# RWKV-7 recurrence in 64-token chunks, both directions in one pass, with all block inverses on GpSimd

### What does this kernel compute?

```python
def wkv7_scan(s0, r, w, k, v, kk, a, reverse):
    def step(s, inp):
        rt, wt, kt, vt, kkt, at = inp
        sa = jnp.einsum('bhvk,bhk->bhv', s, -kkt)
        s = s * wt[:, :, None, :] + sa[..., None] * (kkt * at)[:, :, None, :] + vt[..., None] * kt[:, :, None, :]
        return s, jnp.einsum('bhvk,bhk->bhv', s, rt)
    ...
    s_fin, ys = lax.scan(step, s0, xs, reverse=reverse)

for dirn in range(2):
    ...
    s_fin, yd = wkv7_scan(s_init[:, dirn], r, decay, k_eff, v, kk, a, dirn == 1)
    ...
y = outs[0] + outs[1]          # then a group norm per head, a bonus, a gate, and the product with w_o
```

### What does the change do?

The windows become chunks of 64 tokens (ten a pass), and every product is one of 64x64 in a quadrant of TensorE, chosen by head and chunk parity. Forward and backward pass of a pair are interleaved in one program. Inside a chunk the 32x32 block inverses come from GpSimd for all pairs, each batch with a transposed copy, and a 64x64 inverse is put together from them (`below`, `inverse`), so the solve is one product with it (`solved`). The state passes through eight steps per direction; VectorE scales the forward state, ScalarE the backward one. The masking is a multiplication in place of a predicated copy, and the group norm's centring is one product with a matrix, its reciprocal taken on 10 columns. Core of the diff:

```diff
+SW = 64
+SN = T // SW
+SL = LAT // SW
+SIDE = (slice(0, SW), slice(SW, 2 * SW))
...
+                def store_inverses(i):
+
+                    sp.wait_ge(inv_pool, i + 1)
+                    n, q = batch(inv_d, i).shape[0], INV_PAIRS[i][2]
+                    for to, buf in ((inv_d, inv_x), (invt_d, inv_a)):
+                        sp.dma_start(batch(to, i), buf[i][0:n, 0:q, :, :].rearrange("p q r c -> p (q r c)")
+                                     ).then_inc(x_inv_stored, 16)
+                    sp.wait_ge(x_inv_stored, 32 * (i + 1))
...
+                def load_inverted(m, d):
+
+                    sp.dma_start(xd[d][:, :, :], inv_v[2 * m + d]).then_inc(xc_landed[d], 16)
...
+                    sp.wait_ge(y_done, m + 1)
+                    if m == 0:
+                        store_inverses(1)
+                        load_blocks(2, KD)
+                    for d in range(2):
+                        load_inverted(m + 1, d)
+                    if m == 2:
+                        store_inverses(2)
+                        load_blocks(3, KD)
+                    if m == 4:
+                        store_inverses(3)
...
+                pool.tensor_copy(blocks_in, x.rearrange("p q r c -> p q c r")).then_inc(inv_pool, 1)
...
-            pool.wait_ge(prep_ready, 2 * KD)
-            pool.memset(at_[:, :, :, :, :], 0.0)
-            pool.memset(dt_[:, :, :], 0.0)
-            pool.wait_ge(blk_stored[0], 16 * KD)
-            pool.memset(sb_[:, :, :], 0.0).then_inc(zeroed, 1)
+            pool.wait_ge(prep_ready, 16)
+            invert(0)
+            pool.wait_ge(x_inv_stored, 32)
+            for d in range(2):
+                pool.memset(tt[d][:, :, :], 0.0)
+                pool.memset(gp[d][:, :, :], 0.0)
+            pool.drain()
+            for d in range(2):
+                for p in range(2):
+                    last = slice(SW * p + 32, SW * p + SW)
+                    op = pool.tensor_copy(gp[d][last, :, 32:SW], ident[last, last].unsqueeze(1).to_broadcast([32, SN, 32]))
+                    if d and p:
+                        op.then_inc(presets_made, 1)
+                    pool.drain()
             for i in range(1, 4):
                 invert(i)
...
+                def quad(out, lhs, rhs, row, col, start=True, stop=True):
+
+                    return pe.matmul(out, lhs, rhs, start=start, stop=stop, tile_position=(SW * row, SW * col),
+                                     skip_group_check=True)
...
+                def triangles(d, g):
+
+                    n, base = 3 * d + g, 2 * ((3 * d + g) % 2)
+                    if n == 0:
+                        settled(b3_landed[0], 48 * (m + 1))
+                    if n == 3:
+                        settled(b3_landed[1], 48 * (m + 1))
+                    if n >= 2:
+                        settled(tri_ready, 6 * m + n - 1)
+                    for w in range(2 * g, min(2 * g + 2, NW)):
+                        for c in range(2):
+                            for p in range(2):
+                                s = slice(w * P + SW * p, w * P + SW * p + SW)
+                                for h in range(2):
+                                    out = banks[SIDE[p], base + h, 256 * (w % 2) + P * c:256 * (w % 2) + P * c + P]
+                                    mm = quad(out.rearrange("p (c n) -> p c n", c=2), bk[d][SIDE[h], 1 - c, s],
+                                              ar[d][SIDE[h], :, s], h, p)
+                    mm.then_inc(tri_done, 1)
...
+                def below(d):
+
+                    settled(xc_landed[d], 64 * (m + 1))
+                    settled(tri_ready, 6 * m + 3 * d + 3)
+                    settled(tok_ready, SN * m + SN - 1 + d)
+                    for w in range(NW):
+                        for h in range(2):
+                            n = 2 * w + h
+                            for p in range(2):
+                                quad(banks[SIDE[p], 4 + d, 32 * n:32 * n + 32], at_[d][SIDE[p], w, h, 2, :],
+                                     xd[d][SIDE[p], n, :], p, p)
...
+                def inverse(d):
+
+                    settled(tri_ready, 6 * m + 6)
+                    settled(solve_read, 8 * m + 2 * d + 1)
+                    for n in range(SN):
+                        for p in range(2):
+                            mm = quad(banks[SIDE[p], 2 + d, 32 * n:32 * n + 32], gp[d][SIDE[p], n, :],
+                                      xt_[d][SIDE[p], n, :], p, p)
+                    mm.then_inc(solve_done, 1)
...
+                def solved(d):
+
+                    settled(solve_read, 8 * m + 5 + d)
                     for w in range(NW):
-                        n = NW * kind + w
-                        bank = pu[:, (n + 2) % 4 // 2, n % 2, :]
-                        if n < 4:
-                            pe.wait_ge(tri_ready, NW * q + 4 + n // 2)
-                        if kind == 1 and w == 0:
-                            pe.wait_ge(tok_ready, NW * q + NW)
-                        if 4 <= n < 19:
-                            pe.wait_ge(pair_act, 3 * NW * q + n - 3)
-                        if n >= 19:
-                            pe.wait_ge(pair_dve, 3 * NW * q + n - 18)
+                        bank = (d, d, 4 + d, 4 + d, 2 + d)[w]
                         for h in range(2):
-                            if kind == 0:
-                                out, lhs, rhs_ = bank[:, h * P:(h + 1) * P], at_[:, w, h, 0, :], dt_[:, 2 * w + h, :]
-                            elif kind == 1:
-                                out, lhs, rhs_ = bank[:, h * HS:(h + 1) * HS], at_[:, w, h, 1, :], tok[:, w, 2, h * HS:(h + 1) * HS]
-                            else:
-                                cs = slice(w == ctx, 2)
-                                out = bank[:, 0:2 * P].rearrange("p (c h n) -> p c h n", c=2, h=2)[:, cs, h, :]
-                                lhs = dt_[:, 2 * w + h, :] if kind == 2 else gt[:, w, h, :]
-                                rhs_ = (rhs if kind == 2 else rp if kind == 3 else zz)[:, w, cs, h, :]
-                            mm = pe.matmul(out, lhs, rhs_, start=True, stop=True, skip_group_check=True)
-                        mm.then_inc(pair_done, 1)
-
-                def values(w):
+                            at = 256 * (w % 2) + P * h
+                            for p in range(2):
+                                mm = quad(banks[SIDE[p], bank, at:at + P].rearrange("p (c n) -> p c n", c=2),
+                                          tt[d][SIDE[p], 2 * w + h, :], tr[d][SIDE[p], w, h, 0:2, :], p, p)
...
+                def passes(d):
+
+                    settled(solve_read, 8 * m + 7 + d)
+                    settled(z_dve, 2 * m + d + 1)
+                    if d == 0 and norm:
...
+                def values(d):
+
+                    for w in range(NW):
+                        for c, (lhs, kind) in enumerate(((4, 1), (0, 3))):
+                            for p in range(2):
+                                to, b = natural(d, w, p)
+                                for h in range(2):
+                                    quad(banks[SIDE[h], 4 + b, SW * to:SW * to + SW], tr[d][SIDE[p], w, h, lhs, :],
+                                         at_[d][SIDE[p], w, h, kind, :], p, h, start=(d + w + c == 0), stop=False)
...
+                def moved(d, i, p, j):
 
                     for h in range(2):
-                        r = slice(64 * h, 64 * h + 64)
-                        pe.matmul(y_of(w)[r], tok[:, w, 2, r], at_[:, w, h, 2, :], start=(w % 4 == 0), stop=False,
-                                  skip_group_check=True)
+                        mm = quad(banks[SIDE[h], d + 2 * p, SW * j:SW * j + SW], mt[d][SIDE[h], p, j, :],
+                                  sb_[d][SIDE[h], i, :], h, h, start=False)
+                    mm.then_inc(s_done[d], 1)
...
+                below(0)
+                keyed(0)
+                below(1)
+                keyed(1)
+                inverse(0)
+                inverse(1)
+                solved(0)
+                solved(1)
+                passes(0)
+                inputs(0)
+                passes(1)
+                inputs(1)
+                first_step(0)
+                first_step(1)
+                values(0)
+                queries(0)
+                step(0, 1)
+                step(1, 1)
+                settled(qt_ready, 2 * m + 1)
+                values(1)
+                queries(1)
+                step(0, 2)
+                step(1, 2)
+                settled(qt_ready, 2 * m + 2)
+                for i in range(3, SL):
+                    for d in range(2):
+                        for n in ((SL, 0, 1, 2) if i == 3 else (i - 1,)):
+                            seen(d, n)
+                        if i < SL - 1:
+                            step(d, i)
+                for d in range(2):
+                    settled(s_ready[d], (SL + 1) * m + SL + 1)
...
+                    def kept(d, g):
+
```

(219 more changed lines are left out.)

571 lines of the change are left out of this document (248 added, 323 removed).

### What did one profiled run look like?

The page is one execution under the profiler, slowest core; times in us unless marked ns, Lnnn a source line. Parts: engine busy times, 40 slices in busy tenths (PEclk is TensorE's granted clock), DMA queues, the critical chain, the costliest instruction groups (busy, mean ns, idle before and its releaser), DMA issues.

```text
span 3736.1 us, 67641 instructions
## 1 busy us (share of the span) xinstructions
PE 3474.7 (93%) x25106; PEld 3209.7 (86%) x25106; DVE 2017.0 (54%) x3516; ACT 1337.4 (36%) x2306; POOL 1392.3 (37%) x708
## 2 busy tenths in 40 slices
PE   6899999999999998985789999999999899999998
PEld 3789999998899987974688888889998776889997
DVE  7643774564346458569666766435644554431113
ACT  3343224414422245367233332442224323442223
POOL 0454334545643345310671000564335400564334
PEclk9999999999999998986899999999999999999999
DMA  7544554433445443356312111445444300343223
GB/s 270 158 124 147 191 197 141 126 90 113 132 162 185 146 130 114 127 187 219 107 57 61 59 54 30 123 133 176 165 157 123 100 23 1 112 131 90 73 75 119
DMA packets 174289, 460.37 MB, mean 123 GB/s; under 512 B 56892, under 2 KB 66556, under 8 KB 173116
## 3 DMA queue, kind: packets, MB, share of 16 engines
q1 hardware_dynamic: 145596, 438.46, 37.2%
q10 hardware_dynamic: 28512, 19.45, 1.6%
HBM read 419.41 MB, written 38.44 MB: 123 GB/s over the span
## 4 chain that ended last, share of the span: by engine, by line
issue 69%; POOL 16%; PE 6%; POOLq 5%; ACT 1%; DMA 1%; DVE 1%; ACTq 0%; DVEq 0%; SPq 0%
POOL ws L728 16%; POOLq L765 2%; POOLq L760 2%; PE banks L808 2%; PE banks L829 1%; PE banks L813 1%; PE banks L1138 1%; PE banks L839 0%; POOLq L736 0%; PE banks L1108 0%; PE banks L1161 0%; DMA inv_d<-inv_x 0%; DMA wr<-in_w_slabs 0%; DMA l<-in_l 0%; ACT L2043 0%
## 5 line engine op out<-in xcount | busy, mean ns | idle before, releaser
L728 POOL TENSOR_TENSOR ws<-wr,ws 128x1024 fp32r<-128x1024 f32 x509 | 1240.0, 2437 | 2130.8 <-ACT ws L1571 2130.5
L1571 ACT ACTIVATE ws<-wr 128x1024 fp32r<-128x1024 f32 x509 | 538.5, 1058 | 1054.9 <-PE banks L813 441.2
L808 PE MATMUL banks<-hs,ws 128*128 128x320 f32 x3712 | 564.3, 309 | 0.3 <-DVE hs L2703 0.3
L808 PEld LDWEIGHTS banks<-hs,ws 128*128 128x128 f32 x3712 | 549.3, 188 | 1.2 <-DVE hs L2703 0.8
L829 PE MATMUL banks<-hs,ws 128*128 128x320 f32 (+2 forms) x2624 | 443.1, 319 | 46.3 <-DVE hs L2341 14.0
L829 PEld LDWEIGHTS banks<-hs,ws 128*128 128x128 f32 x2624 | 401.1, 192 | 74.6 <-issue 22.3
L829 PE MATMUL banks<-fs,ws 128*128 128x320 f32 x2304 | 373.8, 312 | 13.5 <-DVE fs L3109 7.6
L2482 DVE SCALAR_TENSOR_TENSOR mjunk<-mr,banks 128x1024 f32<-128x1024 f32 x284 | 335.6, 1219 | 73.7 <-DMA mr<-in_m_slabs 50.0
L829 PEld LDWEIGHTS banks<-fs,ws 128*128 128x128 f32 x2304 | 344.2, 188 | 31.3 <-issue 12.2
L808 PE MATMUL banks<-fs,ws 128*128 128x320 f32 x2304 | 351.1, 310 | 0.0
L808 PEld LDWEIGHTS banks<-fs,ws 128*128 128x128 f32 x2304 | 341.7, 188 | 2.3 <-issue 2.3
(11 more groups left out here) (328 smaller groups left out, 4530.9 us busy)
## 6 DMA issues: line engine op xcount, KB each, us to landing
wr<-in_w_slabs SPq DMA_DIRECT2D x509, 512.0 KB, 3.6
mr<-in_m_slabs SPq DMA_DIRECT2D x167, 512.0 KB, 5.2
ar_d<-ar SPq DMA_DIRECT2D x16, 640.0 KB, 3.6
bk_d<-bt SPq DMA_DIRECT2D x16, 640.0 KB, 5.1
ar<-ar_d SPq DMA_DIRECT2D x16, 640.0 KB, 4.2
bk<-bk_d SPq DMA_DIRECT2D x16, 640.0 KB, 5.6
mx<-in_m_slabs SPq DMA_DIRECT2D x16, 512.0 KB, 6.5
rkv<-rkv_d SPq DMA_DIRECT2D x24, 320.0 KB, 4.8
```

Source lines behind the costliest of these rows:

```text
L728: pool.tensor_tensor(ws[s % 2][:, 1, :], wr[:, s % 2, :], ws[s % 2][:, 0, :].bitcast(F32), ALU.subtract).then_inc(lo_ready, 1)
L808: pe.matmul(pu[:, t % 2, h, 0:HT], ws[s % 2][:, 0, k * P:(k + 1) * P], src[:, k, part, h * HT:(h + 1) * HT], start=(k + part == 0), stop=F ...
L1571: act.activation(ws[s % 2][:, 0, :], wr[:, s % 2, :], ACT.Copy).then_inc(hi_ready, 1)
```

### How fast was the old version?

| what | value |
|---|---|
| time, median of 3 (lowest to highest) | 3735.76 us (3729.38 to 3736.93) |
| span of the profiled execution | 3736.1 us |
| TensorE busy | 3474.7 us (93%) |
| VectorE, ScalarE, GpSimd busy | 2017.0, 1337.4, 1392.3 us |
| VectorE's inverse of pair 0: first memset, copy of the result | 1765.28, 1792.5 us |
| first triangular product copied by VectorE | 1796.1 us |
| last output of the recurrence read by VectorE | 2323.39 us |
| first product of the next large matrix | 2330.51 us |
| mean granted TensorE clock | 0.971 |

### What did the forecast say?

TensorE was taken as the limit: pairs fall from 64.1 to about 40 us, less some 40 us of waiting for GpSimd, so the recurrence ends 150 us sooner. Predicted 3588 us, range 3545 to 3655.

### Faster or slower?

Faster: a run takes 2.2% less time than it did.

The kernel takes 3654.72 us (3648.44 to 3656.91, four runs) where it took 3735.83 us: the ratio is 0.9783, 95% interval 0.9769 to 0.9796, 81 us less. The prediction was 3588 us; the time lies 0.3 us inside the upper end of its range, and a little over half of the forecast gain came.

A forecast was written before the change was run, and what follows sets the result against it.

The forecast's parts named there:

- eight pairs of 64.1 us in a row: Recurrence before the change: each pair of heads takes 64.1 us, eight in a row, TensorE busy 59.48 us of 60.
- The prediction's own 152 us: End of the recurrence: last pair done at 2171 instead of 2323, given in the prediction as 150 us less.
- the size of a pair: Recurrence after the change: one pair of heads takes about 40 us, 24 saved, summed from its parts on TensorE.
- pair 1's work behind its inverse: Second pair, once its inverse arrives near 1904: 27 us more, then six pairs of 40 us.
- triangles, transposes, group norm: Part of a pair: triangles in four quadrants, 40 transposes and the norm take 13 us; ScalarE's copies and VectorE's masks as long.
- solve with its copies: Part of a pair: the solve, two quadrants at once, with its copies takes 11 us.
- passes and inputs: Part of a pair: passes and inputs take 5 us.
- states, values, copy out: Part of a pair: seven state steps of about 1 us, values and first steps between, and copy out: 10 us.
- The wait for GpSimd: Start of the recurrence: GpSimd also inverts pair 0, so pair 1's inverse comes near 1904; some 40 us of waiting.
- later batches hide: GpSimd's inversions behind pair 1's: batches 2 and 3 cost no waiting.
- The slower clock: Recurrence: waits keep TensorE's clock near 0.50, a pair takes about 72 us, the kernel 3780 us; slower given 0.05.

### Why was the prediction right, and why by little?

**The main cause of the 81 us.** TensorE was the limit of the recurrence and its products still set most of a pair's time, and products in different quadrants run side by side. A pair took 64.1 us and takes 52.5, 69 us less over the six pairs behind pair 1. With the same products put in an order that stays in one quadrant, in the triangles, values and queries alone, a pair took 65.7 us and the kernel 3740.0 us in one run, what it took before the change (3735.1 on that chip). A triangle product took 0.062 us in the change's order and 0.142 in the other. The page TensorEngine Tiling (Array Packing) of the Trainium skill, section Key Properties, says that different tiles can load weights and multiply in parallel; by these two figures the trace agrees.

Two smaller parts were in no term of the prediction. It counted eight pairs of 64.1 us in a row, but one of them, pair 2, took 75.7 us before, with VectorE idle for 9.81 us until its inverse was loaded. That load stood behind the store of GpSimd's next batch; the change issues it ahead of the store, and by the traces 12 us of the gain are this wait. And 16 us less lie outside the recurrence, without a cause here. Without these 16 us the time would have been about 3671 us, outside the range of 3545 to 3655, so that the time fell inside it is in part luck. (The prediction's own 152 us, taken from 3735.8, would be 3584 us; it said 3588.)

**The step that failed: the size of a pair.** The prediction summed a pair to about 40 us and it takes 52.5. Over the six pairs behind pair 1 that is 75 us of the 88 by which the recurrence, counted from GpSimd's first batch, lasted longer than forecast (494 us in place of 406). Of the rest, 10 us are pair 1's work behind its inverse, put at 27 us and 36.6 long at a mean granted clock of 0.76. By stretches of the pair between 2092.8 and 2145.2 us:

| stretch of a pair | predicted | measured |
|---|---|---|
| return of the loop, TensorE idle | 0 | 4.5 |
| triangles, transposes, group norm | 13 | 17.2 |
| solve with its copies | 11 | 12.4 |
| passes and inputs | 5 | 4.2 |
| states, values, copy out | 10 | 14.1 |

The first line was not in the sum at all. It is a cost of the program, not of the data: one pass of the loop now holds 1142 product records and as many weight loads, where 597 and 596 showed no gap at the return. With the loop written out the gap went; with the next inverses' transfers moved away from it the gap stayed at 4.1 to 4.5 us, and the only two transfers left in it were 16 KB blocks of instructions, the second of which landed 1.68 us before the first product. In the last six pairs before the change that queue carried nothing; now it carries 11 blocks a pair. By these times TensorE waits there for its instructions. Behind the gap the granted clock was 0.58, and the first triangles took 3.6 us for what takes 1.98 at 1.00, which is 1.6 of the 4.2 us by which the second line was put too short; the norm's four groups in it are 5.2 us (1.34, 1.28, 1.31 and 1.25). In the last line TensorE waits twice 0.8 us for VectorE's query sums, and stops three times more, for up to 1.1 us, each time until 1.3 to 1.6 us after a block of instructions has landed. The page Runtime: NRT & Kernel Launch of the Trainium skill, section Instruction fetch mechanics, says that TensorE's instruction memory takes 2048 instructions and that a taken branch to a target outside the window it holds has to wait for the target's fetch. The counts, the gap and the blocks that land in it agree with it. But the return is not the whole of it: with the loop written out, stops of 1 to 3 us came at other places, behind landings of the same kind, so that a pair took 49.0 us and not 46.

**The wait for GpSimd: right.** The forecast was that GpSimd, which now inverts pair 0 as well, would hand pair 1 its inverse some 40 us late. The trace shows TensorE idle for 32.16 us there, and pair 1 took 88.2 us. With pair 0's inverse put back on VectorE, GpSimd began 38 us sooner, pair 1 took 51.8 us, and the kernel 3629.2 us: moving that inverse costs 25.5 us net. That later batches hide was right too.

**The slower clock: not as a whole.** The way to a slower kernel was a clock that stays near 0.50, the lower level of 1.2 GHz. In windows of 42 and 30 us it fell to 0.67 and 0.57 while pair 1 waited and began its solve, and it was 0.91 to 0.97 in the steady pairs, where TensorE is busy 43 of 52.5 us.

**Open.** Some 16 us of the 81 lie outside the recurrence (8.2 before it, 8.0 behind it), and the kernel with the loop written out loses 15.6 us behind the recurrence again; neither has a cause here.

### What carries over to other kernels?

Small products pay in tiles only when consecutive ones lie in different quadrants, and the rate is to be read per order, not per size: 0.062 us against 0.142 here. When many small products replace few large ones, count the instructions of a loop's pass as well as the work. Where TensorE is idle and no engine or data transfer ends it, look at the queues that carry instructions: their packets tell whether the program itself comes too late, 6.7 us of a pair's 52.5 here. Writing the loop out did not cure it: 4.6 us were left. Before an inverse, or any first result, is moved to an idle engine, look at what that engine was to do next: its first batch here held the second pair for 36 us. And a load that is issued behind the store of a later batch waits for that batch: 12 us in the kernel before.

### What was not expected of the hardware?

The return of a loop of some 2,280 TensorE records cost 4.2 to 4.6 us each time, with 16 KB blocks of instructions landing in it, and neither the gap nor the blocks were seen at the return of one of some 1,200. With the program written out in a line, TensorE still stood for 1 to 3 us at a time, each time until 1.2 to 1.6 us after such a block had landed. And products of one quadrant in a row were not four times as slow as round the quadrants but 2.3 times (0.142 against 0.062 us).
